# Convolution stage: the shift taken from blocks 1 to 3, block 4 read among the last diagonals, the sums in another order, the first normed block in row halves

### What does this kernel compute?

```python
def conformer_conv(u, w_in, b_in, w_dw, b_dw, ln_gain, ln_bias, w_out, b_out):
    a, gate = jnp.split(u @ w_in + b_in, 2, axis=-1)
    h = a * jax.nn.sigmoid(gate)
    pad = CONV_WIDTH // 2                      # CONV_WIDTH = 31
    h = lax.conv_general_dilated(
        h, w_dw[:, None, :].astype(h.dtype), window_strides=(1,), padding=[(pad, pad)],
        dimension_numbers=("NWC", "WIO", "NWC"), feature_group_count=D_MODEL) + b_dw
    h = jax.nn.silu(layernorm(h, ln_gain, ln_bias))
    return h @ w_out + b_out

def layernorm(x, gain, bias):
    mu = jnp.mean(xf, axis=-1, keepdims=True)
    var = jnp.mean(jnp.square(xf - mu), axis=-1, keepdims=True)
    return ((xf - mu) * lax.rsqrt(var + NORM_EPS) * gain + bias).astype(x.dtype)
```

### Which lines change?

The shift becomes the mean of blocks 1 to 3 (divisor 384). The wait for GpSimd's block 0 moves from TensorE's shift sum to GpSimd's own subtraction for blocks 0 and 1. ScalarE makes ten more diagonals, reads block 4's partial result, and then makes the rest. VectorE shifts block 4 after four taps of block 6, and block 7 before 6. The sums run in the order 5, 0 to 3, 4, 7, 6, with block 5's first and 19 instead of 23 taps of block 7 ahead of them. The steps from the scale on work in six units: block 0 in two halves of 128 rows, block 1, and then three pairs. The reciprocal is taken in two halves too, and the steps of the units are interleaved differently on VectorE.

```diff
--- before.py
+++ after.py
@@ -551,15 +551,20 @@
 
         CSUM = Event(sem("s_conv_sum"), ["shift", "all"])
         CSH = Event(sem("s_conv_shift"), [0])
-        UNITS = ((0, 2), (2, 2), (5, 1), (4, 1), (6, 1), (7, 1))
+        UNITS = ((5, 1), (0, 2), (2, 2), (4, 1), (7, 1), (6, 1))
         CXP = Event(sem("s_conv_shifted_pool"), (0, 2))
-        CXD = Event(sem("s_conv_shifted"), (5, 4, 6, 7))
+        CXD = Event(sem("s_conv_shifted"), (5, 4, 7, 6))
         CSQ = Event(sem("s_conv_squares"), [u for u, _ in UNITS])
         CDM = Event(sem("s_conv_mean"), [0])
-        CNRM = Event(sem("s_conv_normed"), range(4))
-        CSILU = Event(sem("s_conv_silu"), range(8))
-        CH_ = Event(sem("s_conv_o_hi"), range(4))
-        CL_ = Event(sem("s_conv_o_lo"), range(4))
+
+        LN_UNITS = ((0, 1, 0, 128), (0, 1, 128, 256), (1, 1, 0, 256), (2, 2, 0, 256), (4, 2, 0, 256), (6, 2, 0, 256))
+        CNRM = Event(sem("s_conv_normed"), range(6))
+        CSILU = Event(sem("s_conv_silu"), range(6))
+        CH_ = Event(sem("s_conv_o_hi"), range(6))
+        CL_ = Event(sem("s_conv_o_lo"), range(6))
+
+        def ln_unit(k, tt):
+            return tt if k == 0 else 2 + k // 2
 
         def conv_shifted(u):
             return CXP[u] if u in CXP.value else CXD[u]
@@ -946,30 +951,29 @@
                 taps(2)
                 taps(5)
                 e.wait_ge(*CXX[7])
-                e.wait_ge(*CPOOL[0])
                 e.wait_ge(*CEV[2])
                 e.wait_ge(*CADD[3])
-                sum_of(5, p.acc, 4, True, True).then_inc(CSUM.tick("shift"), 1)
+                sum_of(5, p.acc[:, 1:4, :], 3, True, True).then_inc(CSUM.tick("shift"), 1)
                 def sums(u, n):
                     e.wait_ge(*conv_shifted(u))
-                    sum_of(6, p.acc[:, u:u + n, :], n, u == 0, u == 7)
+                    sum_of(6, p.acc[:, u:u + n, :], n, u == 5, u == 6)
                     e.wait_ge(*CSQ[u])
-                    return sum_of(7, p.sq[:, u:u + n, :], n, u == 0, u == 7)
-
-                taps(7, 0, 22)
+                    return sum_of(7, p.sq[:, u:u + n, :], n, u == 5, u == 6)
+
+                taps(7, 0, 18)
+                sums(5, 1)
                 sums(0, 2)
                 sums(2, 2)
-                sums(5, 1)
-                taps(7, 23, 30)
+                taps(7, 19, 30)
                 sums(4, 1)
-                sums(6, 1)
-                sums(7, 1).then_inc(CSUM.tick("all"), 1)
+                sums(7, 1)
+                sums(6, 1).then_inc(CSUM.tick("all"), 1)
 
                 e.wait_ge(*s_conv_bo[1])
                 for b in range(4):
                     e.matmul(bank(b), ones[0:1, :], p.bo[0:1, (b % 2) * 512:(b % 2) * 512 + 512], start=True, stop=False)
-                gemm_a((S, "y"), c0 + 8, 4, u_ap, (0, 2), fresh=lambda k, tt: [CL_[k // 2]], begins=False, ends=False)
-                gemm_last(S, lambda k, tt: u_ap(4 + k, tt), lambda k, tt: [CL_[2 + k // 2]])
+                gemm_a((S, "y"), c0 + 8, 4, u_ap, (0, 2), fresh=lambda k, tt: [CL_[ln_unit(k, tt)]], begins=False, ends=False)
+                gemm_last(S, lambda k, tt: u_ap(4 + k, tt), lambda k, tt: [CL_[ln_unit(4 + k, tt)]])
 
             def pe_gla(S):
                 p, c0 = PG, first[S]
@@ -1561,29 +1565,32 @@
                 read(3)
                 diags(12)
                 e.wait_ge(*CSUM["shift"])
-                e.activation(p.shift, PS[:, 5 * 512:5 * 512 + 256], ACT.Copy, scale=1.0 / 512).then_inc(CSH.tick(0), 1)
+                e.activation(p.shift, PS[:, 5 * 512:5 * 512 + 256], ACT.Copy, scale=1.0 / 384).then_inc(CSH.tick(0), 1)
+                diags(10)
+                read(4)
                 diags(len(taps_on_pe) - CDIAG.n)
+                square(5, 1)
                 square(0, 2)
                 square(2, 2)
-                square(5, 1)
-                read(4)
                 square(4, 1)
                 read(6)
+                square(7, 1)
                 square(6, 1)
-                square(7, 1)
                 e.wait_ge(*CSUM["all"])
                 e.activation(p.dm, PS[:, 6 * 512:6 * 512 + 256], ACT.Copy, scale=1.0 / 1024).then_inc(CDM.tick(0), 1)
                 e.wait_ge(*MS[S, "ln"])
                 e.activation(p.rsd, p.rsd, ACT.Sqrt, bias=st[:, 201:202]).then_inc(RT.tick((S, "ln")), 1)
 
                 e.activation(st[:, 200:201], ones[:, 0:1], ACT.Silu)
-                for q in range(4):
+                for q, (k, n, lo, hi) in enumerate(LN_UNITS):
                     e.wait_ge(*CNRM[q])
-                    for c in (2 * q, 2 * q + 1):
-                        e.activation(p.acc[:, c, :], p.acc[:, c, :], ACT.Silu, bias=p.pc[:, c, 35:36],
-                                     scale=p.pc[:, c, 34:35]).then_inc(CSILU.tick(c), 1)
-                    e.wait_ge(*CSILU[2 * q + 1])
-                    e.activation(U[:, 2 * q:2 * q + 2, :, 0, :], p.acc[:, 2 * q:2 * q + 2, :].rearrange("p k (t n) -> p k t n", t=2),
+                    for c in range(k, k + n):
+                        ins = e.activation(p.acc[:, c, lo:hi], p.acc[:, c, lo:hi], ACT.Silu, bias=p.pc[:, c, 35:36],
+                                           scale=p.pc[:, c, 34:35])
+                    ins.then_inc(CSILU.tick(q), 1)
+                    e.wait_ge(*CSILU[q])
+                    e.activation(U[:, k:k + n, lo // 128:hi // 128, 0, :],
+                                 p.acc[:, k:k + n, lo:hi].rearrange("p k (t n) -> p k t n", n=128),
                                  ACT.Copy).then_inc(CH_.tick(q), 1)
                 prime()
                 hi_to(first[S + 1])
@@ -2281,16 +2288,15 @@
                     add(c).then_inc(CADD.tick(c), 1)
                 while CDV.n < 3:
                     pump(1)
-                pump(10)
                 e.wait_ge(*CSH[0])
                 shifted(5)
+                pump(4)
                 shifted(4)
                 while CDV.n < 4:
                     pump(1)
+                shifted(7)
                 shifted(6)
-                shifted(7)
                 dm2 = p.dm.unsqueeze(1).to_broadcast([128, 2, 256])
-                rsd2 = p.rsd.unsqueeze(1).to_broadcast([128, 2, 256])
 
                 e.wait_ge(*CDM[0])
                 own(e.tensor_tensor(p.dm2, p.dm, p.dm, ALU.mult))
@@ -2299,29 +2305,43 @@
                                        ALU.subtract).then_inc(MS.tick((S, "ln")), 1)
 
                 def centre(q):
+
                     a = p.acc[:, 2 * q:2 * q + 2, :]
-                    e.wait_ge(*CSQ[7])
+                    e.wait_ge(*CSQ[6])
                     own(e.tensor_tensor(a, a, dm2, ALU.subtract))
 
                 def scale(q):
-                    a = p.acc[:, 2 * q:2 * q + 2, :]
+                    k, n, lo, hi = LN_UNITS[q]
+                    a = p.acc[:, k:k + n, lo:hi]
                     settle()
-                    e.tensor_tensor(a, a, rsd2, ALU.mult).then_inc(CNRM.tick(q), 1)
+                    e.tensor_tensor(a, a, p.rsd[:, lo:hi].unsqueeze(1).to_broadcast([128, n, hi - lo]), ALU.mult).then_inc(CNRM.tick(q), 1)
 
                 def lower(q):
+                    k, n, lo, hi = LN_UNITS[q]
                     e.wait_ge(*CH_[q])
-                    e.tensor_tensor(U[:, 2 * q:2 * q + 2, :, 1, :], p.acc[:, 2 * q:2 * q + 2, :].rearrange("p k (t n) -> p k t n", t=2),
-                                    U[:, 2 * q:2 * q + 2, :, 0, :].bitcast(F32), ALU.subtract).then_inc(CL_.tick(q), 1)
+                    e.tensor_tensor(U[:, k:k + n, lo // 128:hi // 128, 1, :], p.acc[:, k:k + n, lo:hi].rearrange("p k (t n) -> p k t n", n=128),
+                                    U[:, k:k + n, lo // 128:hi // 128, 0, :].bitcast(F32), ALU.subtract).then_inc(CL_.tick(q), 1)
+
 
                 centre(0)
                 e.wait_ge(*RT[S, "ln"])
-                own(e.reciprocal(p.rsd, p.rsd))
-                scale(0)
-                for q in range(1, 4):
-                    centre(q)
-                    scale(q)
-                    lower(q - 1)
+                for tt in range(2):
+                    a = p.rsd[:, tt * 128:tt * 128 + 128]
+                    own(e.reciprocal(a, a))
+                    scale(tt)
+                lower(0)
+                scale(2)
+                lower(1)
+                centre(1)
+                scale(3)
+                lower(2)
+                centre(2)
+                scale(4)
                 lower(3)
+                centre(3)
+                scale(5)
+                lower(4)
+                lower(5)
                 lo_to(first[S + 1])
                 seam(S)
 
@@ -2766,6 +2786,7 @@
                         at = pool_own.now()
                     else:
                         ins.then_inc(CPOOL.tick(0), 1)
+                e.wait_ge(*CPOOL[0])
                 for u in (0, 2):
                     a = p.acc[:, u:u + 2, :]
                     e.wait_ge(*CSH[0])
```

### What did one profiled run look like?

The page is one execution under the profiler, slowest core; times in us unless marked ns, Lnnn a source line. Parts: engine busy times, 40 slices in busy tenths (PEclk is TensorE's granted clock), DMA queues, the critical chain, the costliest instruction groups (busy, mean ns, idle before and its releaser), DMA issues.

```text
span 2294.7 us, 29472 instructions
## 1 busy us (share of the span) xinstructions
PE 2221.9 (97%) x11634; PEld 1879.1 (82%) x11634; DVE 1492.1 (65%) x2081; ACT 1197.5 (52%) x1819; POOL 223.7 (10%) x204
## 2 busy tenths in 40 slices
PE   7999999999999999999999999978999999999999
PEld 7878888977888878889878888757888888798887
DVE  6645655887666767667636666785655898454665
ACT  5555544746445645455555444654444666455443
POOL 0001000652000020000001000001000000162000
PEclk9999999999999999999999999978999999899999
DMA  7535566514555436555545655523665666302553
GB/s 252 184 129 156 194 197 192 165 37 126 192 191 183 150 110 204 184 190 187 165 147 154 201 189 184 171 68 106 197 195 177 187 179 190 111 1 92 185 192 119
DMA packets 201528, 368.93 MB, mean 161 GB/s; under 512 B 6943, under 2 KB 142495, under 8 KB 201392
## 3 DMA queue, kind: packets, MB, share of 16 engines
q1 hardware_dynamic: 197776, 358.70, 47.9%
q0 software_dynamic: 3616, 8.35, 2.1%
HBM read 365.97 MB, written 1.05 MB: 160 GB/s over the span
## 4 chain that ended last, share of the span: by engine, by line
PE 87%; DVE 6%; ACT 4%; issue 1%; POOL 1%; DMA 0%; SPq 0%; DVEq 0%; ACTq 0%
PE PS L656 46%; PE PS L783 14%; PE PS L780 6%; PE PS L767 6%; PE PS L936 2%; PE PS L1257 2%; ACT whi L1313 2%; DVE wlo L1861 1%; PE PS L800 1%; PE PS L1226 1%; PE PS L857 1%; PE PS L801 1%; PE PS L1028 1%; PE PS L782 1%; POOL wlo L2714 1%
## 5 line engine op out<-in xcount | busy, mean ns | idle before, releaser
L1861 DVE TENSOR_TENSOR wlo<-raw,whi 128x1024 fp32r<-128x1024 f32 x658 | 791.8, 1229 | 200.3 <-ACT whi L1313 199.3
L1313 ACT ACTIVATE whi<-raw 128x1024 fp32r<-128x1024 f32 x680 | 699.7, 1055 | 379.7 <-PE PS L656 319.9
L783 PE MATMUL PS<-U,whi 128*128 128x512 f32 x1440 | 508.6, 397 | 5.0 <-DVE wlo L1861 5.0
L656 PE MATMUL PS<-whi,U 128*128 128x512 f32 x1728 | 483.4, 396 | 9.6 <-DVE U L2313 3.4
L656 PEld LDWEIGHTS PS<-whi,U 128*128 128x128 f32 x1728 | 322.5, 189 | 83.7 <-issue 14.3
L780 PE MATMUL PS<-U,wlo 128*128 128x256 f32 x1260 | 353.5, 281 | 0.0
L783 PEld LDWEIGHTS PS<-U,whi 128*128 128x128 f32 x1440 | 264.7, 188 | 58.4 <-issue 6.7
L656 PE MATMUL PS<-wlo,U 128*128 128x512 f32 x864 | 267.8, 391 | 0.0
L1988 DVE TENSOR_TENSOR AR<-PS,AR 128x512 f32<-128x512 f32 x96 | 66.3, 691 | 306.4 <-ACT AR L1400 306.3
L656 PE MATMUL PS<-whi,fH 128*128 128x512 f32 x832 | 258.1, 391 | 0.9 <-DVE fL L2124 0.9
L656 PE MATMUL PS<-whi,fL 128*128 128x512 f32 x832 | 256.3, 389 | 0.0
(11 more groups left out here) (322 smaller groups left out, 2454.3 us busy)
## 6 DMA issues: line engine op xcount, KB each, us to landing
raw<-in_mlp_w_up SPq DMA_DIRECT2D x64, 1024.0 KB, 5.5
raw<-in_mlp_w_down SPq DMA_DIRECT2D x64, 1024.0 KB, 5.0
raw<-in_ret_w_in SPq DMA_DIRECT2D x48, 1024.0 KB, 5.2
raw<-in_m_w_up SPq DMA_DIRECT2D x32, 1024.0 KB, 5.5
raw<-in_m_w_down SPq DMA_DIRECT2D x32, 1024.0 KB, 4.9
raw<-in_kv_w SPq DMA_DIRECT2D x24, 1024.0 KB, 5.3
raw<-in_ret_w_out SPq DMA_DIRECT2D x16, 1024.0 KB, 4.9
raw<-in_gla_w_in SPq DMA_DIRECT2D x12, 1024.0 KB, 5.2
```

The source lines that it names most:

```text
L656: mm = e.matmul(bank(b + nb), a, w[:, nb * 512:(nb + 1) * 512], start=(begins and n < 2), stop=(ends and n >= 4))
L783: mm = e.matmul(o, w_h[:, k, :], U[:, k, :, :, :], start=(k == 0), stop=(k == 7))
L1313: e.activation(split_half(whi, i, x), a, ACT.Copy).then_inc(HI.tick((i, x)), 1)
L1861: e.tensor_tensor(split_half(wlo, i, x), a, split_half(whi, i, x).bitcast(F32), ALU.subtract).then_inc(LO.tick((i, x)), 1)
```

### What were the times without the change?

| stretch, us | what TensorE does | TensorE busy, us | granted clock |
|---|---|---|---|
| 459 to 486 | taps of blocks 2 and 5 | 27.00 | 1.00 |
| 486 to 491 | idle | 0.21 | 0.77 |
| 491 to 495 | shift sum | 3.53 | 0.50 |
| 495 to 505 | taps of block 7, 0 to 22 | 10.00 | 0.97 |
| 505 to 515.7 | sums, taps, sums | 10.70 | 1.00 |
| 515.7 to 519.4 | bias of the output product | 3.65 | 1.00 |
| 519.4 to 522.7 | idle | 0.00 | 0.50 |
| 522.7 to 527 | output product | 4.22 | 0.59 |
| 527 to 544 | output product | 17.00 | 1.00 |

### What was predicted before the run?

The prediction took TensorE to set the time around the change and to bound the stage behind. Its terms, 7.1 + 2.3 + 1.0 - 0.5 = 9.9 us won, gave 2286.3 us, range 2284.3 to 2288.8.

### What happened to the run time?

The edit hardly moved the run time (-0.44%).

The kernel after takes 2285.86 us (median of 4 runs, 2285.10 to 2286.14) against 2296.14 us before (4 runs, 2295.16 to 2296.37): a ratio of 0.9956, with a 95% interval of 0.9938 to 0.9973. The profiled execution took 2285.73 us, with a span of 2283.8 us. In the traces the span is 10.9 us shorter.

What follows compares the result with a forecast made beforehand.

Steps and rivals of the forecast that it cites:

- TensorE's wait for GpSimd's block, and the half clock it left behind: Shift sum: TensorE idles 5.26 us for block 0, then eight passes take 3.75 us; without block 0, 7.6 us won.
- Up to the last sum: Taps of block 2 to last statistics sum on TensorE: last sum near 508.6 instead of 515.7, 7.1 us won.
- the sums wait some 0.5 us: End of the sums: blocks 7 then 6 are shifted behind the last tap, so the sums wait some 0.5 us.
- The pass of 0.224 us: Shift sum: 0.224 us a pass later against 0.47 at half clock; six passes at full clock take 1.35 us.
- VectorE's wait of 6.5 us before block 4: VectorE: reading block 4 among the last diagonals frees it for block 6, ending near 505.1 instead of 511.74.
- The tail: Reciprocal to first output matmul, 5.1 us before: on a half row of one block 2.6 to 2.8, 2.3 us won.
- The clock of the output product: Output product's first 24 matmuls: with idle time cut to about 1 us the clock may hold; up to 1.9, counted 1.0.
- The late weight chunk: Output product: ScalarE's split of the next weight chunk comes about 0.5 us late for the faster TensorE; 0.5 us charged.

### Why was the prediction right, and where a step was not?

**Main cause: TensorE's wait for GpSimd's block, and the half clock it left behind. Right.** The kernel became 10.3 us faster mainly because the shift sum no longer waits for block 0, which GpSimd sums: from the stage's first tap to its last sum TensorE needs 48.44 us instead of 56.31, 7.87 us less. The forecast put 5.26 us of idle time and the slow sum behind it on the path that sets the end. With the wait alone put back into the new kernel, the time was 2292.43 us instead of 2285.2 to 2285.9, and TensorE's chain had again a hole of 5.33 us, a shift sum of 2.90 us instead of 1.29, and 0.29 us more in the taps behind, 7.2 us in all. With the shift alone changed in the old kernel the time was 2288.03 us, and 6.3 of the 7.8 us up to the last sum were won. With matmuls filling the hole of the old kernel the clock stayed at 1.00 and the sum's eight passes took 1.99 us instead of 3.75.

**Up to the last sum: 7.1 us forecast, 7.87 measured. The term was sized a little low.** The step that was off most is the allowance that "the sums wait some 0.5 us" at the end, behind the shifts of blocks 7 and 6. The last twelve passes took 2.67 us instead of 2.60, a wait of 0.07. The forecast also left the taps of block 7 as long as they had been, though the first of them had run at half clock: 10.15 us for 46 is 0.221 us a pass, and after the change all 62 took 0.216 us each, 0.2 us less in all. The pass of 0.224 us that it took for a sum at full clock was read a little high: 20 passes take 4.32 us in both kernels, 0.216 each, and the six of the new shift sum took 1.29 us, not 1.35.

**VectorE's wait of 6.5 us before block 4: it went, but less through its own edit than the forecast suggested.** The prediction gave the earlier reading of block 4 the credit for freeing VectorE, and had block 6 end near 505.1; it ended at 504.54. In the old kernel with the shift alone, and the reading still behind the squares, the wait was 0.85 us. It stood mostly behind the same hole: ScalarE's diagonals waited for the shift. The earlier reading and the new orders together brought 1.5 us; they were not tested one by one.

**The tail: 2.3 us forecast, 2.33 measured.** From last sum to product the time went from 7.04 to 4.71 us. With the old tail (blocks in pairs, one whole reciprocal) put back into the new kernel it was 7.04 again, and the kernel took 2287.29 us. The forecast's terms for the new steps, 1.75 and three times 0.25, add up to 2.5 us, and not to the 2.6 to 2.8 that it wrote; measured from the first reciprocal to the product were 2.79 us, since the half scales took 0.29 us each and short gaps add 0.2. Two half reciprocals cost 0.94 and 0.88 us where a whole one cost 1.75, so nearly nothing is lost by halving, and the first half's Silu and high part run on ScalarE behind the second. The Trainium skill, "VectorE: DVE Perf Modes", section "First, the fixed hardware budget", says that Reciprocal runs as an iterative divide with a repeat count of 8; the trace agrees in that 256 columns take 1.75 us against 0.42 for a subtraction, 4 times as long, and does not show the count of 8.

**The clock of the output product: 1.0 us of credit was given, on the wrong cause.** The prediction said that with the idle time ahead of the product cut to about 1 us "the clock may hold". The trace of the kernel before already spoke against it: TensorE's last bias matmul ended at 519.35, and the clock was down within 0.1 us of that, so that it did not take the 3.4 us of idle time behind it to bring it down:

```profile
519.00:519.50 0.50, 0.35 (x1) 0.00 (x0) 0.47 (x2) 0.13 (x1) 0.00 (x0) 0.93 0.00 0
519.50:520.00 0.50, 0.00 (x0) 0.00 (x0) 0.50 (x1) 0.00 (x0) 0.00 (x0) 0.50 0.00 0
```

(Start and end, length, then busy time of TensorE, weight load, VectorE, ScalarE and GpSimd, granted clock, DMA share and GB/s.) In the kernel after the clock did not hold either: the idle time was cut from 3.4 to 1.1 us, and the clock fell all the same, at about 511.9, the product starting at 1.2 GHz. Product to next stage took 22.15 us instead of 22.32, 0.17 won; when the same kernel was run again the product took 23.43 us, which is 1.1 more than before the change. Ahead of the product, what the engine did before, not how long it idled, tells the cases apart. The four bias matmuls ahead of the idle time read one row; with 128 rows in their place, other numbers in them, and 1.3 us of idle time behind, the clock stayed at 1.00. The next stage then began 2.0 us sooner than in the run beside it and 0.7 us sooner than in the first trace of the kernel after. That is one execution; the medians differ by 1.0 us (2284.15 against 2285.18), and their ranges overlap. In the kernel with the old tail the clock even fell while the bias matmuls still ran, as the stretches of that run show:

```profile
509.70:510.20 0.50, 0.50 (x2) 0.18 (x1) 0.50 (x2) 0.21 (x1) 0.00 (x0) 1.00 0.00 0
510.20:510.70 0.50, 0.50 (x2) 0.18 (x1) 0.50 (x2) 0.48 (x2) 0.00 (x0) 0.96 0.00 0
510.70:511.20 0.50, 0.50 (x2) 0.27 (x1) 0.50 (x1) 0.50 (x1) 0.00 (x0) 0.50 0.00 0
511.20:511.70 0.50, 0.50 (x1) 0.06 (x1) 0.50 (x1) 0.50 (x1) 0.00 (x0) 0.50 0.00 0
```

TensorE is busy for all of each half microsecond, and the clock goes from 1.00 to 0.50 at 510.7. The Trainium skill, "TensorE: Matmul & The Clock Gate", section "Part 1: The HAM clock gate", says that the gate follows how busy TensorE has been, and that the grant is binary, half or full. The grants here agree with the two levels (0.50 and 1.00); for the busy share, here an engine shown as wholly busy lost its clock, and the measurement decides.

**The late weight chunk: 0.5 us charged, none paid.** At half clock the product is slow enough for the split of the next chunk of weights to be in time: TensorE's only wait there is the 1.1 us ahead of it. With bias matmuls on 128 rows, and so at full clock, TensorE did wait, 0.43 us, and the product took 21.46 us, 0.86 less than before the change. Credit and charge of the prediction belong together, 0.5 us net; measured 0.17.

**The sum.** Forecast 7.1 + 2.3 + 1.0 - 0.5 = 9.9 us and 2286.3 us (2296.12 less 9.9 is 2286.2); measured 7.87 + 2.33 + 0.17 = 10.4 us in this stage, and 10.3 us in the medians, 2285.86 us. The stages behind kept it: from the next stage's first transposes to the end both traces take the same time to 0.1 us. That the total is only 0.4 us from the forecast is in part luck: the sums gave 0.8 us more than forecast and the product 0.3 us less.

### What carries over to other kernels?

When the engine that sets the time waits for one operand of a helper quantity (here a shift that any subset of blocks can give), take that quantity from what is there already; the waits seen on the other engines may go with it, so look for the earliest hole before mending the later ones. Price a hole as its length plus the half clock behind it, here 5.3 + 2. Where a chain of small steps stands between a statistic and the first matmul, cut only the first unit small: here half of one block brought 2.33 us for eight more instructions on VectorE and ScalarE. And before crediting a shorter idle time with a clock that holds, look where the clock falls: here it had fallen when the idle time began.

### What was not expected of the hardware?

The clock fell at or behind the four bias matmuls of one row (eight instructions, 3.7 us at full clock) in all seven traces that have them. In two, with the old tail and with the shift alone changed in the old kernel, it fell while they still ran. In three it fell within 0.15 us of their end: in the kernel before, in the second trace of the kernel after, and with the wait for block 0 put back. In the other two it fell 0.85 us behind them (the first trace of the kernel after) and 1.5 us behind them (the old kernel with its hole filled). The matmuls of the same length on 128 rows, with other numbers, kept it at 1.00 through 1.3 us of idle time, in one trace. Passes on all rows do not keep it through a long hole: in the 5.26 us of the kernel before it fell too. How long it stayed down differed between executions of the very same kernel: the product took 22.15 us in one trace and 23.43 us in another, with the clock back at 1.00 from about 515.3 and 517.8 us. The Trainium skill, "TensorE: Matmul & The Clock Gate", section "Part 1: The HAM clock gate", says that the point of change varies from run to run; the two traces agree, with 1.3 us between their products. A gain of a few tenths that is read from the output product alone, as the 0.17 us above, is therefore within what the same kernel does by itself.
